# Windowed attention of a hybrid encoder step: 32-column sample scores, a ring of four chunk buffers, and another spacing of the chunks

## What was changed

Three things change in the stage of windows.

- Samples: the queries are copied into a tile ordered by sample, and each (sample, key head, row half) is one matmul of 32 stationary columns (two heads of 16 queries) against 80 keys, written to 32 lines of the bank: 32 matmuls in two slots, where there were 128 in eight. A line of the scores is now a query of a head pair and the samples lie side by side, so the softmax, the turn and the weighing go by sample. The zeroed tile of masked queries is gone, and the centre, normalise, turn, weigh and collect of the samples lie 12 slots earlier.
- Ring: the q, k and v buffers of the prompt chunks are four, not two; a load is issued three chunks ahead and before the other transfers of its slot.
- Places: chunk c stands in slot 2 + 7c//4 (2, 3, 5, 7, 9, ... 28), not in 4 + 2c (4, 6, ... 34). The dense halves stay at their slots 4 to 34.

```diff
--- before.py
+++ after.py
@@ -197,12 +197,13 @@
 
 
     UNITS = [(g, b) for g in range(2) for b in range(2)]
+    RING = 4
 
     def __init__(self, st, env, io, banks, turned, weighted):
         self.st, self.io, self.banks, self.ident = st, io, banks, env["mask"]("ident")
         self.turned, self.weighted = turned, weighted
         ring = lambda count, name, shape: [st.sb(f"{name}{i}", shape) for i in range(count)]
-        self.q, self.k, self.v = ring(2, "q", [P, 4, CH]), ring(2, "k", [P, 2, P]), ring(2, "v", [P, P])
+        self.q, self.k, self.v = ring(self.RING, "q", [P, 4, CH]), ring(self.RING, "k", [P, 2, P]), ring(self.RING, "v", [P, P])
         self.x, self.stat, self.vt = ring(3, "scores", [P, 4, P]), ring(3, "stat", [P, 6, 4]), ring(3, "v_t", [P, P])
         self.pt, self.ob = st.sb("probs_t", [P, 4, P]), ring(2, "attended", [P, 4, CH])
         self.sink, self.sinkq, self.nsink = st.sb("sink", [P, NH]), st.sb("sink_of_row", [P, 4]), st.sb("sink_negated", [P, 4])
@@ -222,10 +223,10 @@
         sp.dma_start(self.sink[:], self.io["sink"].broadcast_to([P, NH])).then_inc(self.st.sem("sink_in"), 16)
 
     def load(self, sp, c):
-        S, zt, s = self.st.sem, self.io["z"], c % 2
+        S, zt, s = self.st.sem, self.io["z"], c % self.RING
         lo, nk = self.keys(c)
-        if c >= 2:
-            sp.wait_ge(S("scores"), c - 1)
+        if c >= self.RING:
+            sp.wait_ge(S("scores"), c - self.RING + 1)
         keys = slice(lo, lo + nk)
         arrived = S(f"chunk_in{s}")
         sp.dma_start(self.q[s][:], zt[Z_Q:Z_K, :, c * CH:(c + 1) * CH].rearrange("n p t -> p n t")).then_inc(arrived, 16)
@@ -235,8 +236,8 @@
         sp.dma_start(self.v[s][:, 0:nk], zt[Z_V, :, keys]).then_inc(arrived, 16)
 
     def score(self, pe, c):
-        S, s = self.st.sem, c % 2
-        pe.wait_ge(S(f"chunk_in{s}"), 80 * (c // 2 + 1))
+        S, s = self.st.sem, c % self.RING
+        pe.wait_ge(S(f"chunk_in{s}"), 80 * (c // self.RING + 1))
         if c:
             pe.wait_ge(S("exp"), 4 * c)
             pe.wait_ge(S("v_turned"), c)
@@ -1189,10 +1190,15 @@
         self.st, self.io, self.banks, self.ident = st, io, banks, env["mask"]("ident")
         sb, NK = st.sb, self.NK
         self.q, self.k, self.v = sb("q_all", [P, 4, NB * NS]), sb("k_new", [P, 2, T - SEQ + P]), sb("v_new", [P, T - SEQ + P])
-        self.sink, self.ob = sb("sink_of_head", [P, NH]), sb("attended_sample", [P, 4, NB * NS])
+        self.qs = sb("q_by_sample", [P, NB, 4, NS])
+        self.sink, self.ob = sb("sink_of_line", [P, 1]), sb("attended_sample", [P, 4, NB * NS])
         self.kc, self.vc = sb("k_sample", [P, 2, NB, NK]), sb("v_sample", [NK, NB, P])
-        self.qm = sb("q_masked", [P, 4, NB, P])
-        self.x, self.stat, self.pt = sb("scores_sample", [P, NH, NK + 1]), sb("stat_sample", [P, 3, NH]), sb("probs_t_sample", [NK, NH, P])
+        self.x, self.stat, self.pt = sb("scores_sample", [P, NB, NK + 1]), sb("stat_sample", [P, 3, NB]), sb("probs_t_sample", [NK, NB, P])
+
+    @staticmethod
+    def lines(g, b):
+
+        return slice(32 * (2 * g + b), 32 * (2 * g + b) + 32)
 
     def sem(self, name):
         return self.st.sem("sample_" + name)
@@ -1204,7 +1210,7 @@
         for b in range(2):
             eng.dma_start(self.k[64 * b:64 * b + 64, 1], zt[Z_K, 64 - 64 * b:128 - 64 * b, SEQ - P:T]).then_inc(S("qkv_in"), 16)
         eng.dma_start(self.v[:], zt[Z_V, :, SEQ - P:T]).then_inc(S("qkv_in"), 16)
-        eng.dma_start(self.sink[:], io["sink"].broadcast_to([P, NH])).then_inc(S("qkv_in"), 16)
+        eng.dma_start(self.sink[:], io["sink_lines"]).then_inc(S("qkv_in"), 16)
         eng.dma_start(self.kc[:, :, :, NS:self.NK], io["swa_k"]).then_inc(S("cache_in"), 16)
         eng.dma_start(self.vc[NS:self.NK], io["swa_v"]).then_inc(S("cache_in"), 16)
 
@@ -1222,13 +1228,11 @@
 
     def spread_queries(self, pool):
         S, q, k = self.sem, self.q, self.k
-        pool.memset(self.qm[:], 0.0).then_inc(S("q_zero"), 1)
-        pool.wait_ge(S("q_zero"), 1)
         pool.wait_ge(S("qkv_in"), 16 * 6)
         for n in range(2):
             pool.tensor_copy(self.kc[:, n, :, 0:NS], k[:, n, P:].rearrange("p (b s) -> p b s", b=NB)).then_inc(S("k_new"), 1)
-        for b in range(NB):
-            pool.tensor_copy(self.qm[:, :, b, b * NS:(b + 1) * NS], q[:, :, b * NS:(b + 1) * NS]).then_inc(S("q_masked"), 1)
+        for n in range(4):
+            pool.tensor_copy(self.qs[:, :, n, :], q[:, n].rearrange("p (b s) -> p b s", b=NB)).then_inc(S("q_put"), 1)
 
     def turn_value(self, pe, s):
         S = self.sem
@@ -1243,29 +1247,33 @@
         act.wait_ge(S("v_turned"), s + 1)
         act.copy(self.vc[0:NS, s, :], self.banks[0][0:NS, 0:P]).then_inc(S("v_copied"), 1)
 
-    def score(self, pe, h):
+    def score(self, pe, half):
         S, NK = self.sem, self.NK
-        g, b = h // 4, h % 2
-        if h == 0:
-            pe.wait_ge(S("q_masked"), NB)
+        if half == 0:
+            pe.wait_ge(S("q_put"), 4)
             pe.wait_ge(S("k_new"), 2)
             pe.wait_ge(S("cache_in"), 32)
             pe.wait_ge(S("v_copied"), NB)
-        for s in range(NB):
-            mm = pe.matmul(self.banks[b][:, (h // 2) * NK:(h // 2 + 1) * NK], self.qm[64 * b:64 * b + 64, h // 2, s, :],
-                           self.kc[64 * b:64 * b + 64, 0 if b == g else 1, s, :], start=(s == 0), stop=(s == NB - 1), skip_group_check=True)
+        for i in range(NB // 2):
+            s = half * NB // 2 + i
+            for g in range(2):
+                for b in range(2):
+                    mm = pe.matmul(self.banks[half][self.lines(g, b), i * NK:(i + 1) * NK],
+                                   self.qs[64 * b:64 * b + 64, s, 2 * g:2 * g + 2, :].rearrange("p n t -> p (n t)"),
+                                   self.kc[64 * b:64 * b + 64, 0 if b == g else 1, s, :], start=True, stop=True, skip_group_check=True)
         mm.then_inc(S("scores"), 1)
 
     def up(self, x, n):
-        return x.rearrange("p (n o) -> p n o", o=1).broadcast_to([P, NH, n])
+        return x.rearrange("p (n o) -> p n o", o=1).broadcast_to([P, NB, n])
 
     def centre(self, dve):
         S, NK, x, z = self.sem, self.NK, self.x, self.stat
         dve.wait_ge(S("qkv_in"), 16 * 6)
-        dve.wait_ge(S("scores"), NH)
-        for b in range(2):
-            dve.tensor_scalar(x[:, b::2, 0:NK], self.banks[b][:, 0:4 * NK].rearrange("p (n k) -> p n k", n=4), HD ** -0.5, None, ALU.mult).then_inc(S("scored"), 1)
-        dve.tensor_copy(x[:, :, NK], self.sink[:]).then_inc(S("scored"), 1)
+        dve.wait_ge(S("scores"), 2)
+        for half in range(2):
+            dve.tensor_scalar(x[:, half * NB // 2:(half + 1) * NB // 2, 0:NK], self.banks[half][:, 0:4 * NK].rearrange("p (n k) -> p n k", n=4),
+                              HD ** -0.5, None, ALU.mult).then_inc(S("scored"), 1)
+        dve.tensor_copy(x[:, :, NK], self.sink[:].broadcast_to([P, NB])).then_inc(S("scored"), 1)
         dve.wait_ge(S("scored"), 3)
         dve.tensor_reduce(z[:, 0], x[:], AX.X, ALU.max).then_inc(S("maxed"), 1)
         dve.wait_ge(S("maxed"), 1)
@@ -1288,8 +1296,8 @@
     def turn(self, pe, n):
         S, NK = self.sem, self.NK
         pe.wait_ge(S("probs"), 1)
-        for h in range(4 * n, 4 * n + 4):
-            mm = pe.transpose(self.banks[n][0:NK, (h % 4) * P:(h % 4 + 1) * P], self.x[:, h, 0:NK], self.ident)
+        for s in range(4 * n, 4 * n + 4):
+            mm = pe.transpose(self.banks[n][0:NK, (s % 4) * P:(s % 4 + 1) * P], self.x[:, s, 0:NK], self.ident)
         mm.then_inc(S("probs_turned"), 1)
 
     def copy_probs(self, act, n):
@@ -1300,10 +1308,10 @@
     def weigh(self, pe, g):
         S = self.sem
         pe.wait_ge(S("probs_t"), 2)
-        for b in range(2):
-            for s in range(NB):
+        for s in range(NB):
+            for b in range(2):
                 mm = pe.matmul(self.banks[g][64 * b:64 * b + 64, s * 2 * NS:(s + 1) * 2 * NS], self.vc[:, s, g * HD:(g + 1) * HD],
-                               self.pt[:, 4 * g + b:4 * g + b + 3:2, s * NS:(s + 1) * NS], start=True, stop=True, skip_group_check=True)
+                               self.pt[:, s, self.lines(g, b)], start=True, stop=True, skip_group_check=True)
         mm.then_inc(S("weighted"), 1)
 
     def collect(self, dve):
@@ -1335,10 +1343,10 @@
         SLOTS = range(START, END)
         units = {s + 1: u for s, (u, second) in dense.half_at.items() if second and START <= s < END}
         first_unit, first_tile = min(units.values()), env["first_mem_unit"]
-        WINDOW_AT = {c: START + 4 + 2 * c for c in range(NCH)}
+        WINDOW_AT = {c: START + 2 + 7 * c // 4 for c in range(NCH)}
         VALUE_AT = {s: START + 5 + s for s in range(NB)}
-        SCORE_AT = {h: START + 14 + 2 * h for h in range(NH)}
-        CENTRE, NORMALISE, TURN, WEIGH, COLLECT = (START + n for n in (29, 31, 33, 36, 38))
+        SCORE_AT = {half: START + 14 + 2 * half for half in range(2)}
```

(14 more changed lines are left out.)

## The program it belongs to

```python
MIX_W, HEAD_DIM, CHUNK, WINDOW = 512, 64, 64, 128      # 8 query heads, 2 key heads
SEQ, DEC_BATCH, DEC_SEQ, PAST_LEN = 1024, 8, 16, 256
...
def sink_softmax(s, sink):
    sink_col = jnp.broadcast_to(sink.astype(jnp.float32), s.shape[:-1] + (1,))
    return jax.nn.softmax(jnp.concatenate([s, sink_col], axis=-1), axis=-1)[..., :-1]

def swa_prompt(q, k, v, sink):
    B, T, H, hd = q.shape
    G = H // SWA_KV
    nC = T // CHUNK
    qc = q.reshape(B, nC, CHUNK, SWA_KV, G, hd)
    kc = k.reshape(B, nC, CHUNK, SWA_KV, hd)
    vc = v.reshape(B, nC, CHUNK, SWA_KV, hd)
    shifts = list(range(WINDOW_CHUNKS - 1, -1, -1))
    def band(t):
        return jnp.concatenate([jnp.pad(t, ((0, 0), (j, 0), (0, 0), (0, 0), (0, 0)))[:, :nC] for j in shifts], axis=2)
    kb, vb = band(kc), band(vc)
    src = jnp.arange(nC)[:, None] - jnp.array(shifts)[None, :]
    valid = jnp.repeat(src >= 0, CHUNK, axis=1)
    s = jnp.einsum('bnqkgd,bnskd->bnkgqs', qc, kb).astype(jnp.float32) * (hd ** -0.5)
    s = jnp.where(valid[None, :, None, None, None, :], s, NEG)
    p = sink_softmax(s, sink.reshape(SWA_KV, G)[None, None, :, :, None, None])
    o = jnp.einsum('bnkgqs,bnskd->bnqkgd', p.astype(v.dtype), vb)
    return o.reshape(B, T, H * hd)
...
def swa_step(q, k, v, sink, k_cache, v_cache):
    B, S, H, hd = q.shape
    G = H // SWA_KV
    W = k_cache.shape[1]
    kf = jnp.concatenate([k_cache.astype(k.dtype), k], axis=1)
    vf = jnp.concatenate([v_cache.astype(v.dtype), v], axis=1)
    q_pos = PAST_LEN + jnp.arange(S)
    k_pos = jnp.concatenate([PAST_LEN - W + jnp.arange(W), q_pos])
    qch = q_pos // CHUNK
    kch = k_pos // CHUNK
    valid = (kch[None, :] <= qch[:, None]) & (kch[None, :] > qch[:, None] - WINDOW_CHUNKS)
    s = jnp.einsum('bqkgd,bskd->bkgqs', q.reshape(B, S, SWA_KV, G, hd), kf).astype(jnp.float32) * (hd ** -0.5)
    s = jnp.where(valid, s, NEG)
    p = sink_softmax(s, sink.reshape(SWA_KV, G)[None, :, :, None, None])
    o = jnp.einsum('bkgqs,bskd->bqkgd', p.astype(v.dtype), vf).reshape(B, S, H * hd)
    return o, kf[:, -W:], vf[:, -W:]
...
gates = jax.nn.sigmoid(gl.reshape(Bx, T, N_BRANCH, D_MODEL) + b_gate[l])
merged = sum(gates[:, :, n] * (o @ w_branch[l, n]) for n, o in enumerate((oA, oB, oC)))
x = x + merged @ w_out[l]
x = x + cross_attn(rmsnorm(x, norm_x[l]), mk, mv, w_xq[l], w_xo[l])   # mk, mv = mem_kv(mem, ...)
```

## The kernel as it stood

| | us |
|---|---|
| median of 3 runs | 2698.68 (2696.76 to 2699.71) |
| the profiled execution, its own time | 2695.18 |
| its span in the profile | 2693.2 |
| TensorE matmul busy | 2528.2 (94%) |
| TensorE weight load busy | 2376.9 (88%) |
| VectorE busy | 1514.9 (56%) |
| ScalarE busy | 987.0 (37%) |
| GpSimd busy | 307.8 (11%) |
| mean granted TensorE clock | 0.969 |

### Profiler output for the unedited kernel

One profiled execution on the slowest core, in us unless ns is written; L12 is line 12 of the kernel. 1 busy time (PEld: TensorE's weight loads), 2 busy tenths in 40 slices (PEclk: granted clock), 3 DMA queues, 4 the chain that ended last, 5 costly groups with the idle time before them and its releaser, 6 DMA issues. The chain is left out here.

```text
span 2693.2 us, 49431 instructions
## 1 busy us (share of the span) xinstructions
PE 2528.2 (94%) x20502; PEld 2376.9 (88%) x20502; DVE 1514.9 (56%) x2355; ACT 987.0 (37%) x1641; POOL 307.8 (11%) x587
## 2 busy tenths in 40 slices
PE   7999999677999999996999988899999999999997
PEld 6999967566998889976999986799999999989997
DVE  5656547644445555444573315378845787368863
ACT  5233157333233333233133102355533544345542
POOL 0111113200000000000002000021101111123310
PEclk9999999878999999998999998999999999999999
DMA  4222256565233222216674237534345344444443
GB/s 157 66 66 76 99 199 235 189 171 150 77 109 94 89 91 85 90 62 214 202 220 141 89 105 264 173 126 128 128 142 167 126 126 133 142 161 126 128 129 94
DMA packets 225104, 361.47 MB, mean 134 GB/s; under 512 B 46369, under 2 KB 163489, under 8 KB 224097
## 3 DMA queue, kind: packets, MB, share of 16 engines
q1 hardware_dynamic: 212496, 333.92, 39.6%
q0 software_dynamic: 6144, 21.24, 2.1%
q10 hardware_dynamic: 6240, 3.15, 0.4%
HBM read 275.77 MB, written 83.38 MB: 133 GB/s over the span
## 5 line engine op out<-in xcount | busy, mean ns | idle before, releaser
L2155 PE MATMUL ffn_bank<-ffn_shared_x_hi,ffn_shared_w_hi 128*128 128x384 f32 x1248 | 421.6, 338 | 17.8 <-DVE ffn_shared_w_lo L2145 9.7
L2155 PE MATMUL ffn_bank<-ffn_shared_x_lo,ffn_shared_w_hi 128*128 128x384 f32 x1248 | 419.2, 336 | 0.0
L2155 PE MATMUL ffn_bank<-ffn_shared_x_hi,ffn_shared_w_lo 128*128 128x384 f32 x1248 | 419.0, 336 | 0.0
L2138 ACT CAST ffn_shared_w_hi<-ffn_shared_w_raw 128x1024 fp32r<-128x1024 f32 (+1 forms) x228 | 234.7, 1030 | 431.0 <-PE ffn_bank L2155 384.2
L2145 DVE TENSOR_TENSOR ffn_shared_w_lo<-ffn_shared_w_raw,ffn_shared_w_hi 128x1024 fp32r<-128x1024 f32 (+1 forms) x228 | 272.8, 1197 | 176.9 <-ACT ffn_shared_w_hi L2138 176.9
L2155 PE MATMUL mix_bank<-mix_operand,mix_w_hi 128*128 128x384 f32 x1344 | 346.6, 337 | 21.4 <-DVE mix_operand L2335 20.7
L2155 PEld LDWEIGHTS mix_bank<-mix_operand,mix_w_hi 128*128 128x128 f32 x1344 | 244.4, 189 | 24.8 <-DVE mix_w_lo L2145 13.5
L2155 PEld LDWEIGHTS ffn_bank<-ffn_shared_x_hi,ffn_shared_w_hi 128*128 128x128 f32 x1248 | 236.2, 189 | 20.4 <-issue 15.8
L2155 PEld LDWEIGHTS ffn_bank<-ffn_shared_x_hi,ffn_shared_w_lo 128*128 128x128 f32 x1248 | 236.2, 189 | 0.7
L2155 PEld LDWEIGHTS ffn_bank<-ffn_shared_x_lo,ffn_shared_w_hi 128*128 128x128 f32 x1248 | 235.8, 189 | 0.0
L2155 PE MATMUL mix_bank<-mix_operand,mix_w_lo 128*128 128x384 f32 x672 | 225.8, 336 | 0.0
(11 more groups left out here) (362 smaller groups left out, 4756.7 us busy)
## 6 DMA issues: line engine op xcount, KB each, us to landing
ffn_shared_w_raw<-in_w_up SPq DMA_DIRECT2D x132, 512.0 KB, 3.5
win_win_raw<-in_w_in SPq DMA_DIRECT2D x52, 512.0 KB, 3.9
ffn_shared_w_raw<-in_w_down SPq DMA_DIRECT2D x48, 512.0 KB, 3.6
scratch_gates<-delta_gates SPq DMA_DIRECT2D x72, 192.0 KB, 3.8
mix_pieces<-scratch_gates SPq DMA_DIRECT2D x72, 192.0 KB, 3.1
ffn_shared_w_raw<-in_w_xo SPq DMA_DIRECT2D x24, 512.0 KB, 3.8
scratch_features<-prepare_a_r_b_k POOLq DMA_DIRECT2D x12, 768.0 KB, 4.1
ffn_shared_w_raw<-in_w_down SPq DMA_DIRECT2D x24, 384.0 KB, 3.2
```

The lines of the kernel that those rows point to most:

```text
L2138: act.copy(self.hi[j % self.splits][:, 0:kt], self.raw[j % self.raws][:, 0:kt]).then_inc(self.rounded, 1)
L2155: mm = pe.matmul(bank, w[s][:, k, :], x, start=(start and k == 0 and i == 0), stop=(stop and k == kt - 1 and i == 2), skip_group_check=True)
```

## Timing with the edit

Change in run time: -0.44%.

The changed kernel took 2687.6 us (median of 6 runs, 2680.46 to 2691.7), the kernel before in the same runs and those of the first table 2698.82 us: a ratio of 0.9956, 95% interval 0.9941 to 0.9970, so 11.2 us less. Timed again beside the kernel before it took 2685.35 us at a ratio of 0.9954 (0.9937 to 0.9971). The execution that was profiled took 2683.42 us and its span is 2681.5 us.

The account below looks back on a forecast made before the run. The prediction took TensorE to bound the stage of windows, though not all of it, with a barrier passing lost length to the kernel. Its terms, 12 + 5 + 3 - 2 = 18 us less, gave 2698.7 - 18 = 2681 us, range 2669 to 2692.

Parts of the forecast that it names:

- The sample scores, 12 us: Stage of windows: 96 of 128 sample score matmuls go, almost wholly where TensorE was full, 12 us less.
- The chunk loads, 5 us: Prompt scores in the stage of windows: their 6.4 us of load waits end with loads three chunks ahead, 5 us less.
- The tail, 3 us: Stage's end: window work and late sample steps move before or beside the last dense halves; of 4.9 idle us, 3 less.
- What was given back, 2 us: Stage of windows: TensorE meets the 3.8 us chain from score to value copy in some slots and idles, 2 us back.
- The strongest way to the other side: Stage of windows: clock stays lower, slower window and dense work eats the 18 us, 2699 us; chance of within 0.2% 0.06.

## Afterwards

### Why the prediction was right in direction and range, and wrong in its sum

**The main cause.** The kernel became 11.2 us faster (2698.8 to 2687.6 us, ratio 0.9956, 0.9941 to 0.9970) because 18.8 us of TensorE's busy time for the samples went from the stage of windows and the earlier chunk loads let the chunks move up: with the new sample scores alone the ratio was 0.9968, with the four load buffers too it was 0.9939 (0.9922 to 0.9955). It did not become more because the chunks, closer together, ran into the stores of their own results: VectorE waited 13.9 us for one of two output buffers where it had waited for none, and held TensorE for 8.3 us. With four output buffers and nothing else changed the kernel took 2674.8 us (ratio 0.9923, 0.9908 to 0.9937), 21.4 us less than before, and that wait was gone.

**What bounds the stage.** The prediction said that TensorE bounds it, but not all of it, and that length lost in the stage is lost in the kernel. The second half held: the stage became 10.9 us shorter and the kernel 11.2. The first half was true of the stretch from 600 to 630 us before the change. After it TensorE is idle for 36.4 of 109.7 us, 8.5 us more than before, although its work shrank. Whether it still bounds a part is open: with the sample matmuls in an order that made TensorE busy 3.2 us longer the kernel took 2683.3 us at the same ratio, 0.9955 (0.9939 to 0.9971), but that interval is wider than the 3.2 us, and the stage in its trace is 1.9 us longer.

**The sample scores, 12 us.** The size was wrong and so was the step from busy time to time. The prediction took 128 instructions to 32 at an unchanged 0.126 us each. In fact 64 of 128 went, and those that stayed take 0.024 us each, so the scores fell by 14.6 us (16.1 to 1.5), and the weighing of the samples, which was not in the sum, by 4.2 (6.4 to 2.2). Most of this last fall goes with the clock: with an order in which each matmul writes the same lines as its neighbour, as before the change, the weighing still takes only 3.6 us at its new place, where the granted clock is 1.00 and not 0.50. Of the 16.1 us, which the prediction put almost wholly where TensorE had no idle time, 11.1 stood in the stretch that it read for this, 600 to 630 us, and the rest in the 14 us ahead of it. With the new sample scores and the earlier sample steps alone the kernel was 6.0 us faster by the medians and 8.6 by the ratio (0.9968, 0.9953 to 0.9982), so 18.3 us less busy time were worth at most 12.7. The samples' matmuls had covered other waits: without them TensorE's wait for the chunk loads rose from 6.2 to 13.8 us.

**The chunk loads, 5 us.** The row gives 6.4 us for all waits of the prompt scores, 6.2 of them for loads. Alone, four load buffers and earlier loads gave 2.4 us (0.9991, 0.9979 to 1.0003), not clear of zero. On top of the new sample scores they gave 11.7 us by the medians (2690.2 to 2678.5) and 7.8 by the ratios (0.9968 to 0.9939). So 5 us lies between the two, and what the loads are worth seems to depend on whether the samples' matmuls still stand in the slots. The stage in the traces says the same (3.5 us shorter alone, 7.0 on top), but the times do not show it clear of noise.

**The tail, 3 us.** The step was right in what moves and wrong in what that gives. From the start of the last dense half to the next stage it was 19.7 us before and 8.4 after, in both traces, since the work of the last chunks and of the samples no longer stands behind it. But that work now stands ahead of it, with the waits for the stores among it, and the last dense half starts no earlier: 100.9 us into the stage before, 101.3 after. With scores and load buffers changed but the chunks left in every second slot it starts at 90.6, with four output buffers at the new places at 91.6. Measured from the last prompt score, which the new places put six slots earlier, the tail is even longer, 17.6 us before and 19.5 to 20.0 after. The idle time that the 3 us were to come from grew: in the last 19 us before the next stage TensorE is idle for 6.3 us before and 10.6 after. In sum the new places brought nothing measurable to this kernel: with them 2687.6 and 2685.4 us (ratios 0.9956 and 0.9954), without them 2678.5 us (0.9939), and the intervals overlap.

**What was given back, 2 us.** The prediction named the chain from a score to its value copy. TensorE's wait for that copy did rise, from at most 0.2 us to 7.8, but it stayed 7.2 us when four output buffers made the kernel 0.3% faster, so it isn't what kept the gain at 11. The term that was missing is the output ring. Half of the chunks at the new places stand three slots (steps of the stage's order of work) behind the chunk two before, not four, so the store of that chunk is issued only two slots ahead of the copy that needs its buffer, where it was three. The store is also issued late: it stands in one queue behind loads of dense weights which wait 20.6 us in all for VectorE. This alone does no harm. Before the change those waits were 29.0 us long and no copy waited for a store, and with the old places kept they were 20.1 us and the copies waited 2.9 us, not 13.9.

**The clock.** The strongest way to the other side was that the clock stays at its lower level. It did not act: the granted clock of the stage, a mixture of the two levels, is 0.80 before and 0.81 after. The clock does not explain the shortfall either. With the samples' matmuls in serial order and two output buffers it was 0.88 and the stage 111.6 us long; with four output buffers it was 0.87 and the stage 100.2 us.

**Why the range still held.** The forecast was 2681 us, the time 2687.6. The busy time that went was under-sized by 6.8 us (12 for 18.8), and what came back as waiting, 8.5 us more idle time of TensorE in the stage, was forecast as a fall. The two errors covered each other in part, which was luck. The kernel with the new sample scores and the load buffers, but the old places, was 17.6 us faster by the medians, close to the sum of 18; it did not get there by the sum's terms either, as TensorE's busy time in its stage is 14.4 us less and its idle time 0.8 us more, not less.

**Left open.** Whether the new places are worth anything with four output buffers is not settled: the traces' stages are 100.2 us at the new and 104.1 us at the old places, but the intervals of the ratios (0.9908 to 0.9937, 0.9907 to 0.9957) overlap. Of the 9.5 us that four output buffers took from the stage, 4.0 are shorter busy times for the same instructions at a higher clock, and why the clock is higher stays open: it does not follow TensorE's idle time, which is 31.0 us at 0.87, 39.1 at 0.88 and 28.7 at 0.76 in three of the kernels. Issuing the stores ahead of the weight loads, with two buffers kept, was not tried.

### What to carry to other kernels

When filler work is taken from an engine, look for the waits that it covered: here 18.3 us less busy time in the samples' matmuls gave at most 12.7 us, and a wait for loads grew from 6.2 to 13.8 us. When steps are moved closer together, count for every ring, the output ring too, how many slots lie between the issue of a transfer and the step that needs its buffer, and what stands ahead of it in its queue. Work that is moved from behind a point to ahead of it shortens a stage only if that point does not come later by as much.

### What the runs showed of the hardware that was not expected

Small matmuls gain twice. Sample scores with a stationary operand of 64 x 32 take 52 ns from one instruction to the next when neighbours write the same 32 lines of the bank, and 24 ns when they write different ones and read different halves of the rows, though each is shown as 229 to 232 ns long in both. In the weighing, where only the lines written differ, it is 56 ns (3.6 us / 64) and 34 ns (2.2 / 64). The Trainium skill, "TensorEngine Tiling (Array Packing)", section "Key Properties", says that tiles operate independently and that different tiles can load weights and multiply in parallel; the traces agree, with the busy time of the same 64 instructions at 3.3 us in the one order and 1.5 us in the other.

The level of the clock sets the price of such matmuls. In the second trace of the changed kernel the first 32 instructions of the sample scores take 0.76 us at a granted clock of 1.00 and the other 32 take 1.29 us at 0.50, which is why that group shows 2.1 us there and 1.5 in the first trace. The 64 instructions of the weighing took 6.4 us at 0.50 before the change and 3.6 us at 1.00 at their new place, both times with neighbours that write the same lines.

Stores of 128 KB took longer to land as the stage became denser: the median from issue to landing was 2.4 us before and 3.8 us after, with the share of busy DMA time at 0.56 and 0.63.
